# Cached keys turned on VectorE in 32x32 blocks, and pages laid out with four tokens to a partition

## The chip, the cores and the metric

The kernel runs on one core of a Trainium2 chip. The metric is the device time of one execution in microseconds (us). Three runs of the kernel before took 3032.96, 3034.32 and 3034.36 us, median 3034.32. The profiled execution, from which all rows below come, spans 3034.9 us, 0.6 us over that median.

## The reference

One hybrid decoder layer for two groups of requests: a prompt of 512 tokens, and 8 sample requests of 4 new tokens each that already have 4096 tokens in a paged cache. All is fp32. Only the attention of the sample requests over their cache is touched:

```python
# 16 query heads in 4 groups, head_dim 64; pages of 128 tokens x (4 x 64); 32 pages to a request
k_full = cache_k[page_table]                       # 8 requests x 4096 tokens
kmean  = mean(k_full over blocks of 256 tokens)    # 16 blocks
gate   = einsum('btcgd,bntcd->btcgn', q, kmean)    # for each query: the 3 best blocks
_, sel = top_k(gate, 3)
s_sel  = q . keys of the selected blocks * 64**-0.5
s_own  = q . k_new * 64**-0.5, causal              # the 4 new tokens
p      = softmax(concat(s_sel, s_own))
o      = p . (values of the same tokens)
mix    = concat(att, recurrent) @ w_out            # then layer norm, a gated ConvFFN, layer norm
```

The kernel computes the scores against all 4096 tokens, takes a block's gate as the sum of its scores, and masks the blocks that weren't selected.

## The kernel before, in words

**The stage.** The cached attention lies at about 969 to 1259 us of the 3035. Ahead of it stands the prompt's attention, behind it the rest of the output projection. The stage is written as a loop over `CACHE_SLOTS` = 43 slots on each of PE, ACT and DVE. A slot `t` below 32 covers four pages (512 tokens) of keys for two requests, `b` = 0 and 1; `divmod(t, 8)` gives the pair of requests and the group of four pages. The values of slot `v = t - V_FROM` (`V_FROM` = 10) follow ten slots later, when the softmax over a whole pair of requests is known.

**One slot, keys.** PE turns eight pages of keys so that the head dimension lies along the partitions (`turn_keys`, L1175: 16 transposes of 128x128 into PSUM banks 0 to 3). ACT copies the half of request 0 from PSUM to SBUF (L1929), DVE that of request 1 (L2675). PE multiplies: four matmuls of 32 query rows by 512 tokens (`scores`, L1261; each takes one 32-column strip of the array). ACT copies the scores from PSUM in halves of 256 tokens and sums them for the gates (`score_copy`, L1898), and DVE takes the maxima (`block_max`, L2633). After eight slots DVE forms selection and softmax terms (`softmax_terms`, L2641 to L2656) and ACT the exponentials (L1904).

**One slot, values.** PE turns the weights (`turn_weights`, L1287), ACT copies them (L1917), and PE multiplies 16 times by the value pages (`values`, L1304).

**Between them.** In 15 of the slots (`HALF_SLOT`, every second one from 11 to 35, and 7 and 38) PE computes half of the output projection for one tile of 128 columns (`half_tile`, L1222: 16 matmuls of 272 columns), which DVE adds to the residual (L2606). A sixteenth tile follows the loop.

**Loads.** The pages of step `s` (64 steps, keys and values interleaved, `PAGE_STEPS`) come by two queues: SP loads four pages for request 0, POOL four for request 1 (`load_pages`, L475 and L476). A page is one DMA of 128 KB, a token to a partition, 1 KB each. Buffer `s % 4` of the queue has to be free: the transposes of the keys or the last value matmul free it. SP also loads the weights of the half tiles (L574, 512 KB each) and, when the pages are done, those of the rest of the output projection (L587, for PE's L1363). At the program's start SP loads the prompt's input as four DMAs of 128 rows of 8 KB on all 128 partitions (L488), and then the sample's input as one DMA of 32 rows of 8 KB on partitions 0 to 31 (L489). The recurrent part's output for the sample tokens (`dec_out`) is loaded, before the stage, as 32 rows of 4 KB.

**Order.** Everything is written out by hand: each engine runs its instructions in the order of its loop, and semaphores join them. A matmul in fp32 is two instructions in the trace's counts.

Of the kernel before, what the change touches and what calls it, by code (L numbers as in the profile page):

```python
# [14 lines left out]
ALU = mybir.AluOpType  # L15
ACT = mybir.ActivationFunctionType
AX = mybir.AxisListType.X
# [100 lines left out]
def hybrid_layer_kernel(nc, x_prompt, x_sample, cache_k, cache_v, page_table, state_wkv, state_shift, state_conv,  # L118
# [5 lines left out]
    with ctx:  # L124
# [94 lines left out]
        def after(name, step, n, s):  # L219
# [10 lines left out]
                 "gn_mu_mm gn_sq gn_var_mm gn_root gn_ev rot_mm rope_ev rope_chain kvt_mm kvt_ev swap_mm qk_laid qsw_ev kvt_out "  # L230
                 "sc_mm max_ev pexp_ev pnorm_ev pt_mm pt_ev ao_mm ao_ev att_chain "
                 "page_in kt_ev_a kt_ev_d qk_mm sc_ev bmax_ev soft_ev pexpd_ev ptd_mm ptd_ev pv_mm oq_ev oqt_mm of_ev osw_mm dec_ev half_mm att_mm gn_chain")
# [36 lines left out]
        QBD = WORK[:, 0:512].rearrange("p (r b q) -> p r b q", r=2, b=DEC_BATCH)  # L269
        QSW = WORK[:, 512:768].rearrange("p (f n) -> p f n", n=N_DEC)  # L270
# [13 lines left out]
        SC_W = PAST_LEN + N_DEC  # L284
        SCR_AT = [[BIG[:, F0 + 512 * c:F0 + 512 * c + 512] for c in range(8)] + [BIG[:, F0 + PAST_LEN:F0 + SC_W]],
                  [BIG[:, (8 + c) * TOK:(8 + c) * TOK + SEQ] for c in range(4)] + [C[:, 640 + 512 * c:1152 + 512 * c] for c in range(4)] + [C[:, 2688:2688 + N_DEC]]]
        KTD = [[BIG[:, F0 + 4160 + 1024 * (2 * j + b):F0 + 5184 + 1024 * (2 * j + b)].rearrange("p (r n) -> p r n", n=512)
                for b in range(2)] for j in range(2)]
# [4 lines left out]
        DS = [BIG[:, o:o + 128] for o in (F0 + 9664, F0 + 9792)]  # L293
        GATE_S, KEEP_S, MAX_S, BIAS_S, SUM_S = ([x[:, 18 * j:18 * j + 17] for x in DS] for j in range(5))
        TOP_S, ALL_S, INV_S = ([x[:, 90 + j:91 + j] for x in DS] for j in range(3))
        RK = BIG[:, E0:E0 + 512].rearrange("p (c i j) -> p c i j", c=2, j=16)
# [142 lines left out]
        HALF_SLOT = [7, 11, 13, 15, 17, 19, 21, 23, 25, 27, 29, 31, 33, 35, 38]  # L439
# [23 lines left out]
        def load_pages(eng, b, fill=None):  # L463
# [4 lines left out]
            for s, kind, n in PAGE_STEPS:  # L468
# [267 lines left out]
        def _(pe):  # L736
# [427 lines left out]
            def turn_keys(t):  # L1164

                for b in BOTH:
                    j = page_buffer(K_STEP[t], b)
                    pe.wait_ge(page_landed[j], 64 * (K_STEP[t] // 4) + 64)
                    if t:
                        pe.wait_ge(S["kt_ev_d" if b else "kt_ev_a"], t)  # L1170
                    if b and t - 1 in HALF_SLOT:
                        pe.wait_ge(acc_free, IN_TILES + HALF_SLOT.index(t - 1) + 3)
                    for r in BOTH:
                        for g in range(4):
                            last = nc.tensor.transpose(ps[:, 2 * b + r, g * P:(g + 1) * P], pg[j][:, g, r * P:(r + 1) * P], ident)  # L1175
                    last.then_inc(page_free[j], 1)

            for q in range(8):
                a, b, v = 2 * q, 2 * q + 1, q // 2
                if q == 7:  # L1180
                    pe.wait_ge(S["max_ev"], 64)
                    turn_keys(0)
                if q == 0:
                    pe.wait_ge(S["rope_ev"], 10)
                    pe.wait_ge(S["gn_root"], 2 * PAIRS)
                    nc.tensor.matmul(ps[:, 7, 0:256], const("swap"), ZT[:, 0:8, SEQ:TOK], start=True, stop=True).then_inc(S["swap_mm"], 1)
# [14 lines left out]
                else:  # L1201
                    pe.wait_ge(S["qsw_ev"], 1)
# [9 lines left out]

            def half_tile(i):
# [4 lines left out]
                if i < 15:  # L1218
                    pe.wait_ge(S["kt_ev_d"], min(HALF_SLOT[i] + 1, 32))
# [6 lines left out]
            def turn_output(bp):  # L1226
                pe.wait_ge(S["oq_ev"], bp + 1)
                nc.tensor.transpose(ps[:, 6, 0:P], OQ, ident).then_inc(S["oqt_mm"], 1)
# [2385 lines left out]
```

## Time and profile before

| | us |
|---|---|
| median of three runs | 3034.32 |
| profiled execution: span | 3034.9 |
| PE busy | 2943.8 (97%) |
| DVE busy | 2002.2 (66%) |
| ACT busy | 834.3 (27%) |
| POOL busy | 298.2 (10%) |
| queue of SP and ACT: 278.66 MB | 29.7% of 16 DMA engines' span |
| queue of POOL: 40.52 MB | 4.3% |

PE is busy nearly throughout, at a granted clock of 0.990 on the mean. The stage in question is the one place where the DMA engines are busy too: four of the 40 slices, 910 to 1290 us among them, move about 280 GB/s, while the span's mean is 106 GB/s. So the span's shares say little of the stage; it has to be read by itself.

### The profile page before, as it was taken

What the parts mean: (1) busy time and instruction counts of PE and PEld (TensorE: products, weight loads), DVE (VectorE), ACT (ScalarE), POOL (GpSimd) and SP (SyncE); (2) the same over time, 40 slices, a digit from 0 to 9 for tenths busy, and PEclk for the clock granted to TensorE, in tenths of its full rate; (3) what the DMA queues carried; (4) which work ended last, traced back from release to release, by engine and by line L of the source; (5) the groups of instructions that cost most, each with busy time, mean ns of one, the idle gap of its engine ahead of it and who ended that gap; (6) DMA issues with size and microseconds to landing.
All of it is one profiled execution on the core that took longest, in us unless ns stands there. A gap on an engine that the chain in (4) does not pass through costs nothing.

```text
span 3034.9 us, 53524 instructions
## 1 busy us (share of the span) xinstructions
PE 2943.8 (97%) x20734; PEld 2397.7 (79%) x20734; DVE 2002.2 (66%) x3792; ACT 834.3 (27%) x1945; POOL 298.2 (10%) x520
## 2 busy tenths in 40 slices
PE   8999999999999999997999999999999999999997
PEld 7888788887775677786888888888888877878776
DVE  4444566658997433168666767667676689787887
ACT  1000144431328534113222222222222233222234
POOL 0000011100002555151000000000000000000002
PEclk9999999999999999998999999999999999999999
DMA  7332000013212999701323233232332335342221
GB/s 191 84 83 80 22 10 11 11 45 84 75 53 79 280 279 282 252 18 60 122 78 129 87 116 117 83 129 80 123 107 92 100 119 190 99 140 90 89 89 73
DMA packets 338065, 322.60 MB, mean 106 GB/s; under 512 B 20602, under 2 KB 323687, under 8 KB 336409
## 3 DMA queue, kind: packets, MB, share of 16 engines
q1 hardware_dynamic: 323284, 278.66, 29.7%
q0 software_dynamic: 14528, 40.52, 4.3%
q8 instruction: 166, 2.72, 0.4%
q14 instruction: 87, 0.70, 0.1%
HBM read 296.37 MB, written 22.74 MB: 105 GB/s over the span
## 4 chain that ended last, share of the span: by engine, by line
PE 82%; DVE 12%; issue 2%; ACT 2%; DMA 1%; POOL 0%; POOLq 0%; SPq 0%; DVEq 0%; ACTq 0%
PE ps L1393 46%; PE ps L853 11%; PE ps L922 7%; PE ps L1363 4%; PE ps L1222 4%; PE ps L777 2%; PE ps L1175 2%; PE ps L1304 1%; PE ps L1261 1%; ACT BIG L1836 1%; PE ps L1287 0%; DVE W L2480 0%; DVE BIG L2479 0%; DVE BIG L2481 0%; DVE W L2478 0%
## 5 line engine op out<-in xcount | busy, mean ns | idle before, releaser
L1393 PE MATMUL ps<-BIG,UA 128*128 128x272 f32 x2288 | 538.9, 393 | 0.4 <-ACT UV L2024 0.4
L1393 PEld LDWEIGHTS ps<-BIG,UA 128*128 128x128 f32 x2288 | 435.7, 190 | 89.3 <-issue 0.8
L1393 PE MATMUL ps<-XT,UA 128*128 128x272 f32 x1400 | 331.6, 393 | 0.0
L1393 PEld LDWEIGHTS ps<-XT,UA 128*128 128x128 f32 x1400 | 266.6, 190 | 54.3
L1393 PE MATMUL ps<-BIG,DA 128*128 128x272 f32 x1200 | 293.7, 393 | 9.7 <-ACT UV L2125 3.4
L1393 PEld LDWEIGHTS ps<-BIG,DA 128*128 128x128 f32 x1200 | 227.0, 190 | 59.5 <-issue 12.2
L777 PE MATMUL ps<-XT,W 128*128 128x272 f32 x768 | 180.4, 396 | 0.7 <-ACT W L1786 0.7
L777 PEld LDWEIGHTS ps<-XT,W 128*128 128x128 f32 x768 | 147.0, 192 | 34.8 <-issue 4.8
L922 PE MATMUL ps<-BIG 64*64 64x64 f32 (+1 forms) x3072 | 144.5, 233 | 13.1 <-issue 5.0
L922 PEld LDWEIGHTS ps<-BIG 64*64 64x64 f32 x3072 | 126.3, 137 | 25.7 <-issue 12.9
L3567 POOL COPY CVT<-GP 128x2 f32<-128x2 f32 x44 | 15.4, 350 | 1005.5 <-DVE GP L3018 822.7
L1393 PE MATMUL ps<-BIG 128*128 128x272 f32 x432 | 108.7, 393 | 0.1
L1393 PE MATMUL ps<-XT,BIG 128*128 128x272 f32 x360 | 90.7, 407 | 12.6 <-issue 8.1
L853 PE MATMUL ps<-BIG,W 128*128 128x272 f32 x416 | 99.8, 393 | 0.0
L853 PE MATMUL ps<-XT,W 128*128 128x272 f32 x416 | 99.8, 393 | 0.0
L1393 PE MATMUL ps<-XB,DA 128*128 128x272 f32 x384 | 96.4, 394 | 1.7 <-ACT BIG L2111 1.7
L853 PE MATMUL ps<-BIG,WORK 128*128 128x272 f32 x416 | 97.7, 393 | 0.0
L1393 PEld LDWEIGHTS ps<-BIG 128*128 128x128 f32 x432 | 81.9, 190 | 17.8 <-issue 1.3
L1393 PEld LDWEIGHTS ps<-XT,BIG 128*128 128x128 f32 x360 | 71.2, 199 | 29.0 <-issue 13.8
L853 PEld LDWEIGHTS ps<-XT,W 128*128 128x128 f32 x416 | 79.0, 190 | 16.8 <-issue 0.8
L853 PEld LDWEIGHTS ps<-BIG,W 128*128 128x128 f32 x416 | 79.0, 190 | 16.7 <-issue 0.8
L853 PEld LDWEIGHTS ps<-BIG,WORK 128*128 128x128 f32 x416 | 79.1, 190 | 16.4 <-issue 0.4
(657 smaller groups left out, 5389.4 us busy)
## 6 DMA issues: line engine op xcount, KB each, us to landing
BIG<-in_w_up_dram SPq DMA_DIRECT2D x176, 512.0 KB, 5.4
W<-in_w_in_dram SPq DMA_DIRECT2D x38, 1024.0 KB, 5.8
BIG<-in_w_down_dram SPq DMA_DIRECT2D x96, 384.0 KB, 3.9
W<-in_cache_k_dram SPq DMA_DIRECT2D x128, 128.0 KB, 3.6
W<-in_cache_k_dram POOLq DMA_DIRECT2D x128, 128.0 KB, 3.6
W<-in_cache_v_dram SPq DMA_DIRECT2D x128, 128.0 KB, 3.5
W<-in_cache_v_dram POOLq DMA_DIRECT2D x128, 128.0 KB, 3.5
h_keep<-H SPq DMA_DIRECT2D x22, 544.0 KB, 2.7
```

The lines of the kernel that those rows point to most:

```text
L777: last = nc.tensor.matmul(ps[0:width, 2 * acc + h, 0:HALF], wt[u][:, k, 0:width], XT[:, k, h * HALF:(h + 1) * HALF], start=k == 0, stop=k ...
L853: last = nc.tensor.matmul(ps[:, bank, 0:HALF], weights[:, k * P:(k + 1) * P], x[:, k], start=start and k == 0, stop=k == 7, skip_group_che ...
L922: last = nc.tensor.matmul(ps[heads[e ^ cross], bank, at:at + width], lhsT[heads[e]], rhs[heads[e]], start=start, stop=stop, skip_group_che ...
L1175: last = nc.tensor.transpose(ps[:, 2 * b + r, g * P:(g + 1) * P], pg[j][:, g, r * P:(r + 1) * P], ident)
L1222: last = nc.tensor.matmul(ps[:, acc + h, 0:HALF], WH[i % 4][:, k], ZT[:, ATT_TILES + k, h * HALF:(h + 1) * HALF], start=k == 0, stop=k == 7)
L1261: last = nc.tensor.matmul(ps[o:o + 32, 4, :], qb(r, 2 * bp + b), KTD[t % 2][b][:, r], start=True, stop=True, skip_group_check=True)
L1304: last = nc.tensor.matmul(ps[o:o + 32, 7, 0:P], PTD[c % 2][:, g * P + o:g * P + o + 32], pg[pair[b]][:, g, r * P:(r + 1) * P], start=(c == ...
L1363: last = nc.tensor.matmul(ps[:, 2 * (i % 2) + h, 0:HALF], wd[:, k, m * P:(m + 1) * P], ZT[:, k, h * HALF:(h + 1) * HALF], start=k == 0, st ...
L1393: last = nc.tensor.matmul(ps[:, bank, 0:HALF], weights[:, k], x[:, k], start=start and k == 0, stop=k == kc - 1, skip_group_check=not start)
L1836: nc.scalar.activation(x, x, ACT.Exp, bias=STAT[:, n % 3, i:i + 1], scale=-1.0, accum_out=STAT[:, 3 + n % 3, i:i + 1]).then_inc(S["pexp_ev ...
L3567: nc.gpsimd.tensor_copy(CVT[:, f, 0:2], gp[:, SEQ:SEQ + 2])
```

## The change

Pages are loaded with four tokens to a partition: page `g` of a step goes to partitions 32g to 32g+31 as rows of 4 KB, keys and values alike. Keys are turned by DVE alone, with one block transpose of 128x1024 for each request and slot, from SBUF to SBUF; the transpose frees the page buffer. PE's `turn_keys` and the two copies out of PSUM are gone. The scores of two slots are computed at once, by 64 matmuls of 32 query rows by 256 columns, each on a 32x32 tile of the array: 4 steps `k` over the head dimension, 2 requests, 2 pairs of groups `r`, 4 partition groups `g`, into PSUM banks 0 to 3. For these the queries are spread over the four partition groups (`spread_queries`, `sample_queries`, in two halves). The scores against the new tokens are computed early for all requests (`own_keys`, `own_scores`). The softmax terms of a pair of requests move from the end of its eighth slot to the next slot, ACT's exponentials behind the weights, and the half tiles one slot forward.

```diff
-        HALF_SLOT = [7, 11, 13, 15, 17, 19, 21, 23, 25, 27, 29, 31, 33, 35, 38]
+        HALF_SLOT = [6, 10, 12, 14, 16, 18, 20, 22, 24, 26, 28, 30, 32, 35, 38]
...
+        KTD = [BIG[:, F0 + 4160 + 2048 * b:F0 + 6208 + 2048 * b] for b in range(2)]
...
                 for g in range(4):
                     row = eng.value_load(pages[0:1, bass.ds((2 * bp + b) * N_PAGES + 4 * i + g, 1)])
-                    eng.dma_start(pg[j][:, g], (ck, cv)[kind][bass.ds(row, 1)].rearrange("a p n -> (a p) n")).then_inc(page_landed[j], 16)
+                    page = (ck, cv)[kind][bass.ds(row, 1)].rearrange("a (p j) n -> a p (j n)", j=4)
+                    eng.dma_start(pg[j][32 * g:32 * g + 32].rearrange("p j n -> p (j n)"), page).then_inc(page_landed[j], 16)
...
-            def turn_keys(t):
-
-                for b in BOTH:
-                    j = page_buffer(K_STEP[t], b)
-                    pe.wait_ge(page_landed[j], 64 * (K_STEP[t] // 4) + 64)
...
-                    for r in BOTH:
-                        for g in range(4):
-                            last = nc.tensor.transpose(ps[:, 2 * b + r, g * P:(g + 1) * P], pg[j][:, g, r * P:(r + 1) * P], ident)
-                    last.then_inc(page_free[j], 1)
+            def spread_queries(half, bank):
+
+                for k in range(4):
+                    for g in range(4):
+                        last = nc.tensor.matmul(ps[32 * g:32 * g + 32, bank, k * P:(k + 1) * P], ident[:, 32 * k:32 * k + 32],
+                                                ZT[:, 0:8, SEQ + 16 * half:SEQ + 16 * half + 16], start=True, stop=True, skip_group_check=True)
+                return last
...
             def half_tile(i):
...
-                if i < 15:
-                    pe.wait_ge(S["kt_ev_d"], min(HALF_SLOT[i] + 1, 32))
+                pe.wait_ge(S["sc_ev"], 4 + 4 * min(HALF_SLOT[i] // 2, 16) if i < 15 else 68)
...
-            def scores(t):
-
-                bp = t // 8
-                pe.wait_ge(S["kt_ev_a"], t + 1)
-                pe.wait_ge(S["kt_ev_d"], t + 1)
-                pe.wait_ge(S["sc_ev"], 2 * t + 4)
-                for b in BOTH:
-                    for r in BOTH:
-                        o = 32 * (2 * b + r)
-                        last = nc.tensor.matmul(ps[o:o + 32, 4, :], qb(r, 2 * bp + b), KTD[t % 2][b][:, r], start=True, stop=True,
-                                                skip_group_check=True)
-                last.then_inc(S["qk_mm"], 1)
...
+            def scores(n):
+
+                half = n // 8
+                for st in BOTH:
+                    for b in BOTH:
+                        step = K_STEP[2 * n + st]
+                        pe.wait_ge(page_free[page_buffer(step, b)], step // 4 + 2)
+                pe.wait_ge(S["sc_ev"], 4 * n + 4)
+                if 2 * n in HALF_SLOT:
+                    pe.wait_ge(acc_free, IN_TILES + HALF_SLOT.index(2 * n) + 3)
+                for k in range(4):
+                    for b in BOTH:
+                        for r in BOTH:
+                            o, h = 32 * (2 * b + r), 2 * r + k // 2
+                            keys = KTD[b].rearrange("p (j h c t) -> p h c j t", h=4, c=2, t=32)[:, h, k % 2]
+                            for g in range(4):
+                                rows = slice(32 * g, 32 * g + 32)
+                                last = nc.tensor.matmul(ps[o:o + 32, g, 0:256], QB[half][rows, n // 4 % 2 * 2 + b, h, k % 2], keys[rows],
+                                                        start=k == 0, stop=k == 3, skip_group_check=True)
                 last.then_inc(S["qk_mm"], 1)
...
             for t in range(CACHE_SLOTS):
                 v = t - V_FROM
-                if 0 < t < 32:
-                    turn_keys(t)
-                if t < 32 and t % 8:
-                    scores(t - 1)
...
                 if t in HALF_SLOT:
...
                     half_tile(HALF_SLOT.index(t))
+                if t < 32 and t % 2:
+                    scores(t // 2)
...
-                    nc.scalar.activation(KTD[t % 2][0], ps[:, 0:2, :], ACT.Copy).then_inc(S["kt_ev_a"], 1)
...
+            def sample_queries(half, spread):
+
+                to = QB_AT[half].rearrange("p (b h c v t f e) -> p b h c v t f e", b=4, h=4, c=2, v=2, t=4, f=2)
+                spread = spread.rearrange("p (k f b t) -> p k f b t", k=4, f=8, b=4)
+                for k in range(4):
+                    e, c = divmod(k, 2)
+                    for h in range(4):
+                        l = nc.vector.tensor_copy(to[:, :, h, c, h % 2, :, :, e].rearrange("p b t f -> p f b t"), spread[:, k, 2 * h:2 * h + 2])
+                l.then_inc(S["qk_laid"], 1)
...
             for t in range(CACHE_SLOTS):
                 v = t - V_FROM
+                if t < 32:
+                    step = K_STEP[t]
+                    if t > 1:
+                        dve.wait_ge(S["qk_mm"], t // 2)
+                    for b in range(2):
+                        j = page_buffer(step, b)
+                        dve.wait_ge(page_landed[j], 64 * (step // 4) + 64)
+                        nc.vector.transpose(KTD[b][:, 1024 * (t % 2):1024 * (t % 2) + 1024],
+                                            pg[j].rearrange("p j n -> p (j n)")).then_inc(page_free[j], 1)
...
+                if t < 32 and t % 8 in (3, 5, 7):
+                    block_max(t - 3)
+                    block_max(t - 2)
...
                 if t - 1 in HALF_SLOT:
                     half_tile(HALF_SLOT.index(t - 1))
-                if t < 32:
...
-                    nc.vector.tensor_copy(KTD[t % 2][1], ps[:, 2:4, :]).then_inc(S["kt_ev_d"], 1)
...
+            nc.gpsimd.memset(QB_AT[0], 0.0).then_inc(S["pair_pool"], 1)
```

How the instructions of PE stand in the middle of the stage, before: two slots, from one half tile (L1222) to the next (L1175 turns keys, L1261 is the scores, L1287 turns weights, L1304 is the values).

```order
L1222 MATMUL ps<-BIG 128x272 x16
L1175 MATMUL ps<-C,W 128x128 x16
L1261 MATMUL ps<-BIG,WORK 32x512 x4
L1287 MATMUL ps<-C,BIG 128x128 x4
L1304 MATMUL ps<-W,BIG 32x128 x16
L1175 MATMUL ps<-C,W 128x128 x16
L1261 MATMUL ps<-BIG,WORK 32x512 x4
L1287 MATMUL ps<-C,BIG 128x128 x4
L1304 MATMUL ps<-W,BIG 32x128 x16
L1222 MATMUL ps<-BIG,WORK 128x272 x16
```

And PE at the same place now (L1216 is the half tile, L1301 turns weights, L1318 is the values, L1287 the scores).

```order
L1216 MATMUL ps<-BIG,WORK 128x272 x16
L1301 MATMUL ps<-C,BIG 128x128 x4
L1318 MATMUL ps<-W,BIG 32x128 x16
L1287 MATMUL ps<-BIG 32x256 x64
L1301 MATMUL ps<-C,BIG 128x128 x4
L1318 MATMUL ps<-W,BIG 32x128 x16
L1216 MATMUL ps<-BIG,WORK 128x272 x16
```

32 transposes and 8 score matmuls have left the two slots, and 64 score matmuls of half the columns have come, once in two slots, between the values of the first and the weights of the second.

DVE at that place before, from one half tile's addition (L2606) to the next (L2675 copies turned keys, L2633 takes maxima).

```order
L2606 SCALAR_TENSOR_TENSOR XT<-XT,ps 128x544
L2675 COPY BIG<-ps 128x1024
L2633 TENSOR_REDUCE BIG<-BIG 128x2
L2675 COPY BIG<-ps 128x1024
L2633 TENSOR_REDUCE BIG<-BIG 128x2
```

And DVE now (L2617 is the addition, L2683 the block transposes, L2644 the maxima).

```order
L2617 SCALAR_TENSOR_TENSOR XT<-XT,ps 128x544
L2683 STREAM_TRANSPOSE BIG<-W 128x1024 x4
L2644 TENSOR_REDUCE BIG<-BIG 128x2 x2
L2617 SCALAR_TENSOR_TENSOR XT<-XT,ps 128x544
L2683 STREAM_TRANSPOSE BIG<-W 128x1024 x4
```

Two copies out of PSUM have become four block transposes between SBUF buffers, ahead of both slots' maxima.

## Rows read from the trace of the kernel before

**Rows 1.** Windows of the stage: busy us of each engine, granted clock, DMA share, GB/s.

```profile
core 0: us, PE busy (x) PEld busy (x) DVE busy (x) ACT busy (x) POOL busy (x), PEclk, DMA share, GB/s
969.00:1000.00 31.00, 28.91 (x223) 19.02 (x221) 17.68 (x47) 21.74 (x54) 15.25 (x28) 1.00 0.64 193
...
1040.00:1200.00 160.00, 158.18 (x1532) 118.67 (x1525) 56.18 (x115) 67.72 (x211) 82.00 (x151) 1.00 0.91 281
```

**Rows 2.** DMA queues, 1040 to 1200 us: packets, MB, share; issues: KB each, us to landing.

```profile
q1 hardware_dynamic: 32010, 25.09, 50.7%
q0 software_dynamic: 7153, 19.54, 39.9%
...
W<-in_cache_v_dram POOLq DMA_DIRECT2D x79, 128.0 KB, 3.6
```

**Rows 3.** Chain of waits in two slots: start us, us, what.

```profile
1114.93 7.53 PE ps L1222 x32
...
1124.43 0.99 PE ps L1261 x8
1125.43 0.59 PE ps L1287 x4
1126.02 1.01 PE ps L1304 x32
1127.03 1.90 PE ps L1175 x16
...
1132.44 0.66 PE ps L1222 x2
```

**Rows 4.** Waits, 1020 to 1243 us: total us, times, longest.

```profile
DVE XT L2606 <- PE ps L1222: 102.8, 14, 10.1
...
POOL W L476 <- issue: 78.5, 195, 2.9
```

**Rows 5.** Timeline of POOL, each row the issue of one page.

```profile
1019.74 0.55 POOL L476 DMA_DIRECT2D W<-in_cache_v_dram  x1 [7.92 <-PE ps L1175]
...
1022.75 0.55 POOL L476 DMA_DIRECT2D W<-in_cache_v_dram  x1 [0.37 <-issue]
1023.67 0.55 POOL L476 DMA_DIRECT2D W<-in_cache_k_dram  x1 [0.37 <-issue]
```

**Rows 6.** Groups of instructions, 969 to 1260 us: busy us, mean ns; idle before.

```profile
L2675 DVE COPY BIG<-ps 128x1024 f32<-128x1024 f32 x32 | 39.2, 1225 | 54.2 <-PE ps L1175 49.3 <-ACT BIG L1841 4.9
L2633 DVE TENSOR_REDUCE BIG<-BIG 128x2 f32<-128x512 f32 x24 | 16.1, 677 | 1.8 <-ACT BIG L1898 1.8
L2606 DVE SCALAR_TENSOR_TENSOR XT<-XT,ps 128x544 f32<-128x544 f32 x16 | 11.5, 722 | 106.0 <-PE ps L1222 106.0
...
L2578 DVE TENSOR_SCALAR BIG<-BIG,WORK 128x512 f32<-128x512 f32 x3 | 1.4, 482 | 0.0
...
L2537 DVE COPY WORK<-BIG 64x32 f32<-64x32 f32 x4 | 0.7, 188 | 0.0
...
L1898 ACT ACTIVATE BIG<-ps 128x256 f32<-128x256 f32 x48 | 17.9, 380 | 17.6 <-PE ps L1261 16.1 <-PE ps L1274 1.4
```

**Rows 7.** Timeline of SP's queue: the issue of x_sample's load.

```profile
3.42 0.45 SPq L489 DMA_DIRECT2D BIG<-in_x_sample_dram  x1
```

**Rows 8.** Windows of x_prompt's load, then x_sample's (columns as in Rows 1).

```profile
10.00:13.00 3.00, 3.00 (x27) 3.00 (x26) 2.08 (x3) 1.59 (x3) 0.00 (x0) 1.00 0.99 421
13.40:14.30 0.90, 0.47 (x5) 0.23 (x3) 0.72 (x2) 0.60 (x1) 0.00 (x0) 1.00 1.00 198
```

**Rows 9.** DMA issues, 940 to 970 us: count, KB each, us to landing.

```profile
W<-in_cache_k_dram POOLq DMA_DIRECT2D x9, 128.0 KB, 3.1
...
WORK<-dec_out POOLq DMA_DIRECT2D x1, 128.0 KB, 4.2
```

**Rows 10.** Timeline of SP's queue at the stage's end.

```profile
1208.51 31.85 SPq L476 DMA_DIRECT2D W<-in_cache_v_dram  x28
1243.26 6.06 SPq L587 DMA_DIRECT2D W<-in_w_out_dram  x4
```

More of the change, by code:

```diff
@@ L1265, in own_scores @@
[L1265 to L1274 removed]
+            pe.wait_ge(S["max_ev"], 64)
@@ new lines, in _, with own_keys, own_scores @@
+            pe.wait_ge(S["qk_laid"], 2)
+            def own_keys():
+                for k in range(4):
+                    last = nc.tensor.matmul(ps[0:32, 6, 64 * k:64 * k + 64], ident[:, 32 * k:32 * k + 32], ZT[:, 8:10, SEQ:TOK],
+                                            start=True, stop=True, skip_group_check=True)
+                last.then_inc(S["own_mm"], 1)
+            def own_scores(half):
+                if half == 0:
+                    pe.wait_ge(S["own_ev"], 1)
+                else:
+                    pe.wait_ge(S["qk_laid"], 3)
+                for i in BOTH:
+                    for b in BOTH:
+                        for r in BOTH:
+                            o = 32 * (2 * b + r)
+                            for k in range(4):
+                                last = nc.tensor.matmul(ps[o:o + 32, 6, N_DEC * i:N_DEC * (i + 1)], QB[half][0:32, 2 * i + b, 2 * r + k // 2, k % 2],
+                                                        KOWN[:, k, r], start=k == 0, stop=k == 3, skip_group_check=True)
+                last.then_inc(S["own_mm"], 1)
@@ L1285, in turn_weights @@
                     pe.wait_ge(S["ptd_ev"], 9 * bp + c + (c > 0))
-                for g in range(4):
-                    last = nc.tensor.transpose(ps[:, 5, g * P:(g + 1) * P], SCR_AT[bp % 2][c][:, g * P:(g + 1) * P], ident)
+                for j in range(4):
+                    last = nc.tensor.transpose(ps[:, 5, j * P:(j + 1) * P], SCR_AT[bp % 2][c][:, j * P:(j + 1) * P], ident)
                 last.then_inc(S["ptd_mm"], 1)
@@ L1940, in _ @@
                         block_exp(t // 8 - 1, n)
-                if 0 <= v < 32:
-                    weights(v)
-                if t < 32 and t % 8 == 7:
+                if t < 32 and t % 2:
+                    score_copy(t - 1)
                     score_copy(t)
@@ L2615, in sample_norm @@
                     dve.wait_ge(S["ot_mm"], 1)
[L2616 removed]
+                    nc.vector.tensor_copy(o8, eight(ps[:, 4, 0:256])).then_inc(S["ot_ev"], 1)
                 elif step == 1:
@@ new lines, in _ @@
+                if t == 0:
+                    dve.wait_ge(S["own_mm"], 1)
+                    nc.vector.tensor_copy(KOWN.rearrange("p k r n -> p (k r n)"), ps[0:32, 6, 0:256]).then_inc(S["own_ev"], 1)
+                if t in (1, 4):
+                    half = t // 4
+                    own = OWN[:, 64 * half:64 * half + 64]
+                    dve.wait_ge(S["own_mm"], 2 * half + 2)
+                    nc.vector.tensor_tensor(own, ps[:, 6, 0:64], own, ALU.add).then_inc(S["own_ev"], 1)
+                    if half == 0:
+                        link(nc.vector.memset(QB_AT[1], 0.0))
```

178 lines of the change are left out of this document (77 added, 101 removed).

## The prediction

> **What bounds the kernel now.** I read the windows of the stage first [rows 1]. From 1040 to 1200 us PE is busy 158.18 of 160 us at a granted clock of 1.00, so PE bounds the stage. DMA stands close behind it: a share of 0.91 at 281 GB/s, which at a share of 1 would be 281 / 0.91 = 309 GB/s. The two queues agree with that: SP's moves 25.09 MB in 50.7% of 160 us, 309 GB/s, and POOL's 19.54 MB in 39.9%, 306 GB/s [rows 2]. DVE with 56 and ACT with 68 us have room.
>
> The chain of waits shows what PE does [rows 3]: from one half tile at 1114.93 to the next at 1132.44 it is PE throughout, 17.5 us per two slots. One half tile takes 7.53; of each slot, turning keys takes 1.90, scores 0.99, turning weights 0.59, values 1.01. The waits say the same from the other side [rows 4]: DVE stands 102.8 us for half tiles, while POOL's queue mostly waits for nothing but its own issuing, 195 times. One of its pages follows the last after 1023.67 - 1022.75 = 0.92 us [rows 5]. Two slots need 16 pages from POOL (two steps of keys, two of values, four pages each), 14.7 us, so POOL alone keeps two slots from being shorter than that.
>
> **The change on PE.** Gone per two slots: 2 x 1.90 + 2 x 0.99 = 5.8 us. New: 64 score matmuls, X. No 16-fold tiling stands in the trace. The row of scores before has four matmuls of 512 columns, on four strips at once, in 0.99 us [rows 3]. A matmul of 256 columns takes half of that, 0.50. If all 16 tiles run at once, 64 matmuls are four rounds: X = 2.0 us. If only four run at once, as in that row, it is 16 rounds: X = 7.9. Between them: the values' row has 32 instructions in 1.01 us, 0.032 each, and 128 instructions at that pace are 4.0 us. I take 2.0, since the 16 matmuls that stand next to each other in the order use 16 different tiles and the bank of each partition group is its own; both ends stay for the range. PE then needs 7.53 + 2 x (0.59 + 1.01) + 2.0 = 12.7 us per two slots where it needed 17.5; with X = 4.0 it is 14.7, with 7.9 it is 18.6.
>
> **The change on DVE and ACT.** Gone per slot: a copy of 1.23 us from DVE [rows 6] and one of about that size from ACT. New per slot: two block transposes of 128x1024. No row shows one. A DVE copy of the same shape out of PSUM takes 1.23; from SBUF, 128x512 takes 0.48 [rows 6], so 1024 columns would take at least 0.96; a pass there and one back would be 2 x 1.23 = 2.45. I take 1.23, the row of the same shape. That makes 4 x 1.23 = 4.9 us per two slots, and 2 x 0.68 for the maxima and 0.72 for the half tile's addition come to 7.0 [rows 6]. There is one pair of buffers for turned keys, so the transposes wait for the last score matmuls, and behind them on DVE stand the maxima and the addition that frees PE's banks. Their cover is PE's half tile, weights and values, 7.53 + 2 x 1.60 = 10.7 us: 7.0 hides, and at 2.45 a transpose (11.9) 1.2 us per two slots would show, still below the 17.5 of before. So I cost DVE and ACT at nothing in the middle of the stage.
>
> In the first ten slots there are no values and hardly a half tile, so that cover is gone: transposes 4.9, scores 2.0 and the four copies of scores (380 ns each [rows 6], longer with their sums) follow each other, some 9 us per two slots. Before, ten slots took the 51 us from 969 to 1020 less a half tile of 7.5, so 8.7 per two slots, with the DMA engines free for a third of the time (share 0.64 from 969 to 1000 [rows 1]). `sample_queries` has 32 small copies where 16 were, 0.19 us each [rows 6]: +3 us on DVE, half of it in an early slot, and a memset of 128x1024 comes to DVE and one to POOL, 1 us each by the 128x512 row. `own_scores`, done early, leaves the ends of the pairs of requests. I take 0 for all this, between -5 and +5.
>
> **What is late next: the pages.** Their number, size and order on both queues stay; POOL's issuing stays. What changes is where they land: 32 partitions at a time. The trace has one load of that shape in large: x_sample, 32 rows of 8 KB [rows 7]. While it lands the engines are fully busy (share 1.00) and move 198 GB/s; as busy (share 0.99), x_prompt's load on 128 partitions, of the same row size, moves 421 [rows 8]. That is about half, and some of the 198 is due to small packets behind it. A single transfer of the pages' new shape, 32 rows of 4 KB, landed 4.2 us after its issue where a page of the old shape on the same queue took 3.1 [rows 9]. So a transfer into 32 partitions goes at about 212 GB/s, half of x_prompt's rate.
>
> The Trainium skill's page "SBUF — State Buffer", section "Door 1: The DMA port swizzle (why [64,N] ≈ [32,N])", gives the same halves a cause: partitions 0 to 63 reach eight of SBUF's 16 DMA ports, 64 to 127 the other eight. It states 189 GB/s for 32 partitions at 1 MiB, near the 198 of the row.
>
> Here two queues run, each going through the page places 0, 1, 2, 3. If what is in flight always shares one place's limit, the rate is 212. If it never does, nothing slows the queues and it is at least the 309 of now. No row shows which places share a limit, nor two such transfers at once; I take even odds in bytes, the mean of 1/212 and 1/309, which is 251 GB/s. From 1019.74 on, the first page of step 12 [rows 5], there are 52 steps of 1.049 MB and 12 half-tile loads of 0.524 MB to come, 60.8 MB. Before, the last of them was followed by the next weights at 1243.26 [rows 10]: 223.5 us, 272 GB/s, PE's pace. At 251 GB/s they take 242 us: **+19 us**. PE would need 11 x 12.7 for slots 10 to 31, and for the rest 31 as before (223.5 - 11 x 17.5), 171 us, and POOL's issuing 208 x 0.92 = 191, so DMA ends last. The break-even is 272 GB/s.
>
> **Sum.** The profiled execution spans 3034.9, 0.6 over the median. 3034.9 + 19 + 0 for the early slots gives **3054 us**. The stage stands alone in time (PE's output projection waits for its end), so what it loses is lost whole.
>
> **Rivals.**
>
> A, the limit throughout. Both queues go through the places in the same order, and one that is ahead waits for buffers that PE or DVE frees for both within a microsecond or two. Then the rate is 212: 60.8 / 0.212 = 287 us, +64, 3099. Against it: the queues' paces differ (SP issues 28 pages in 31.85 us, 1.14 each, at the stage's end [rows 10], POOL one in 0.92), so the places drift against each other. Chance 18%, for 3080 and above. The Trainium skill's page "SBUF — State Buffer", section "Can I just issue two DMAs to hit both halves?", speaks for this rival: two transfers at once, one to partition 0 and one to 64, gained only 6% over one. No row here shows two such transfers; 1.06 x 212 = 225 GB/s would make 270 us, +47, about 3081.
>
> B, the other side: faster. The engines drift apart until one half takes what the other doesn't, and 4 KB rows cost less overhead than 1 KB rows; the rate stays at 309 or more. Then 60.8 / 0.309 = 197 us, and POOL's 191 stands next: -26 us, 3008 to 3012; from 272 GB/s on it is a gain. For it: several pages lie in each queue at a time (an issue every 0.92 us, a landing after 3.6 [rows 2, 5]), to different places. Against it: two queues that both run at 309 of 309 leave no slack for any meeting. Chance 28%, most of it between 3008 and 3028.
>
> C, the tiles or transposes are late instead. With X = 7.9 PE needs 18.6 per two slots, 1.1 x 11 = 12 us more than before, and in the first ten slots 6 us per two slots, 30 in all, less what overlaps with the pages there: 3034.9 + 12 + 20 = 3067. It decides from X = 6.8 on, where PE is back at 17.5. Chance 10%.
>
> That the change doesn't do what it says, with keys still turned on PE, is excluded by the order: no transposes of 128x128 stand there.
>
> **How the numbers follow.** Forecast, a rate between 225 and 268 GB/s, 44%; A 18%; B 28%; C 10%. The forecast's own range is 3038 to 3080. For 8 in 10 I go from 3012 (B's better part) to 3085 (A's nearer part). A measurement of this kernel tells about 0.2%, 6 us, from no change. Faster: B's 28% and a little of the forecast's upper rates, 0.31. Slower: A, C and most of the forecast, 0.61. The band between has 0.08.
>
> **What would show it.** In the profile after, PE should have gaps in front of the values (L1318) or DVE in front of the transposes (L2683), released by the page DMAs; DMA share near 1 with fewer GB/s than 281 from 1040 on; median time to landing of a page above 3.6 us [rows 2]. Score matmuls: 64 (128 instructions) in about 2.0 us; 4.0 or 7.9 shows the other bounds. A transpose near 1.23 us. Wrong would be: 300 GB/s or more in the stage with the output projection's L1363 beginning before 1259 us (B), or PE at 100% there (C), or landing times that don't change.

## The result and the profile after

The changed kernel takes 3090.97 us (median of 4 runs, 3089.10 to 3100.84) against 3033.99: a ratio of 1.0196, 95% interval 1.0182 to 1.0209, slower by 57 us. The forecast was 3054 with a range up to 3085: right in its direction and in the resource, too small by two thirds. (In the diff ahead one view is misprinted: the kernel's page is rearranged to "(a p) (j n)".)

The profiled execution spans 3087.4 us, 52.5 more than before. First its windows, with the columns of [rows 1].

```profile
969.00:1000.00 31.00, 22.12 (x366) 14.15 (x368) 19.80 (x56) 14.10 (x39) 9.62 (x20) 0.77 0.50 138
...
1040.00:1200.00 160.00, 130.39 (x1940) 98.21 (x1915) 68.01 (x108) 41.93 (x165) 65.14 (x134) 0.88 1.02 242
```

PE's 158 busy us of 160 have become 130, at a granted clock of 0.88, and the DMA engines are full: a share of 1.02 moves 242 GB/s, where 0.91 moved 281 before. The bound has gone from PE to the pages. The same stretch in the view of the DMA queues, answering to [rows 2]:

```profile
q1 hardware_dynamic: 14576, 21.30, 56.9%
q0 software_dynamic: 6251, 17.08, 44.2%
...
W<-in_cache_v_dram POOLq DMA_DIRECT2D x68, 128.0 KB, 8.3
```

Both queues move less in more of the engines' time, and a page lands 8.3 us after its issue instead of 3.6. The waits from 960 to 1320 us (us in total, times, longest) show who stands for it, beside [rows 4]:

```profile
POOL W L478 <- issue: 106.4, 228, 5.6
...
POOL W L478 <- DVE BIG L2683: 77.8, 21, 11.1
DVE BIG L2683 <- PE ps L1287: 69.8, 15, 10.3
...
DVE BIG L2683 <- DMA W<-in_cache_k_dram: 41.5, 10, 10.3
...
PE ps L1318 <- DMA W<-in_cache_v_dram: 11.7, 6, 3.4
```

DVE's transposes wait 41.5 us for key pages and PE's values 11.7 us for value pages. POOL's queue waits for buffers that the transposes free. And the chain of waits, from 1110 to 1140 us, where before it was PE throughout [rows 3]:

```profile
1098.49 11.98 DMA W<-in_cache_v_dram
...
1115.35 9.20 PE ps L1216 x32
...
1132.52 7.78 DMA W<-in_cache_v_dram
```

It goes through landings of value pages of 12.0 and 7.8 us, and a half tile takes 9.2 us instead of 7.53.

**Where the 52.5 us lie.** Four points in time divide the stage. The first is POOL's first page, in its timeline before and then after (start us, us, what, idle time before):

```profile
962.38 0.58 POOL L476 DMA_DIRECT2D W<-in_cache_k_dram  x1 [1.47 <-issue]
...
960.03 0.49 POOL L478 DMA_DIRECT2D W<-in_cache_k_dram  x1 [1.50 <-issue]
```

The second is POOL's first value page (step 12), in the changed kernel:

```profile
1030.45 0.49 POOL L478 DMA_DIRECT2D W<-in_cache_v_dram  x1 [6.22 <-DVE BIG L2683]
```

The third is SP's next weights behind its last page, in the timeline of its queue:

```profile
1288.56 11.80 SPq L589 DMA_DIRECT2D W<-in_w_out_dram  x4
```

The fourth is the first matmul of the output projection (L1382), in PE's timeline, with what leads up to it:

```profile
1292.78 1.71 PE L1318 MATMUL ps<-W,BIG 128*32 128x128 f32 x32 [2.18 <-DMA W<-in_cache_v_dram]
1297.92 1.94 PE L1318 MATMUL ps<-W,BIG 128*32 128x128 f32 x32 [3.44 <-DMA W<-in_cache_v_dram]
...
1301.25 10.21 PE L1216 MATMUL ps<-BIG,WORK 128*128 128x272 f32 x32
...
1314.62 5.77 PE L1382 MATMUL ps<-BIG,W 128*128 128x272 f32 x24 [2.93 <-DVE BIG L2610]
```

And PE's last half tile and first matmul of the output projection (L1363) in the kernel before:

```profile
1248.25 7.51 PE L1222 MATMUL ps<-BIG,WORK 128*128 128x272 f32 x32
...
1258.90 3.57 PE L1363 MATMUL ps<-BIG,W 128*128 128x272 f32 x9 [2.92 <-DVE BIG L2599]
```

Step 12 comes at 1030.45 instead of 1019.74 [rows 5], 10.7 later, though POOL's first page of the stage went out 2.3 us earlier: the early slots lose 13.0. (That start tells nothing: in runs that differ from the changed kernel only in how the pages are loaded it lies between 961.65 and 965.50.) From there to the end of the pages it is 258.1 us instead of 223.5 [rows 5, 10]: +34.6, and 60.8 MB in 258.1 us are 236 GB/s. From there to the output projection it is 26.1 instead of 15.6: +10.4. The last values wait twice for pages, and the last half tile takes 10.21 us. The sum is -2.3 + 13.0 + 34.6 + 10.4 = 55.7; behind the stage 3.2 come back.

The 236 GB/s are a mean. The same 258.1 us in three windows, the first and the last sixth by themselves:

```profile
1030.45:1073.47 43.02, 30.51 (x564) 23.34 (x565) 20.92 (x31) 13.30 (x55) 17.90 (x37) 0.86 0.88 219
1073.47:1245.54 172.07, 143.09 (x2131) 107.05 (x2133) 68.96 (x124) 42.90 (x167) 69.87 (x143) 0.86 1.05 247
1245.54:1288.56 43.02, 37.51 (x386) 29.70 (x379) 9.66 (x36) 13.54 (x47) 13.24 (x27) 0.92 0.88 195
```

With the DMA engines full the pages move at 247 GB/s. In the two end pieces the engines aren't full, and the rate is 219 and 195.

### The profile page after: what moved, and what is told of

It is laid out like the page before. It is cut to its first block, busy times and chain, and to the rows that moved or that the text cites. A ratio compares the mean times of both kernels' runs of the same rounds, so it can differ in the third digit from the quotient of the medians.

```text
span 3087.4 us, 56343 instructions
## 1 busy us (share of the span) xinstructions
PE 2930.0 (95%) x22180; PEld 2383.2 (77%) x22180; DVE 2037.3 (66%) x3839; ACT 803.5 (26%) x1913; POOL 284.8 (9%) x521
## 4 chain that ended last, share of the span: by engine, by line
PE 79%; DVE 12%; issue 3%; ACT 2%; DMA 2%; SPq 1%; POOL 0%; POOLq 0%; DVEq 0%; ACTq 0%
PE ps L1412 45%; PE ps L855 11%; PE ps L924 7%; PE ps L1382 4%; PE ps L1216 3%; PE ps L779 2%; PE ps L1287 1%; DMA W<-in_cache_v_dram 1%; PE ps L1318 1%; ACT BIG L1855 1%; DVE W L2495 0%; DVE BIG L2494 0%; DVE BIG L2496 0%; DVE W L2493 0%; DVE BIG L2683 0%
## 5 line engine op out<-in xcount | busy, mean ns | idle before, releaser
L2683 DVE STREAM_TRANSPOSE BIG<-W 128x1024 f32<-128x1024 f32 x64 | 75.6, 1221 | 117.4 <-PE ps L1287 69.8
```

What stands on the lines that cost most here:

```text
L2683: nc.vector.transpose(KTD[b][:, 1024 * (t % 2):1024 * (t % 2) + 1024], pg[j].rearrange("p j n -> p (j n)")).then_inc(page_free[j], 1)
```

## The experiments

Ratios are to runs of the kernel before on the same chip, 95% intervals behind them.

**The page layout alone, in the kernel before.**

```diff
-                    eng.dma_start(pg[j][:, g], (ck, cv)[kind][bass.ds(row, 1)].rearrange("a p n -> (a p) n")).then_inc(page_landed[j], 16)
+                    page = (ck, cv)[kind][bass.ds(row, 1)].rearrange("a (p j) n -> (a p) (j n)", j=4)
+                    eng.dma_start(pg[j][32 * g:32 * g + 32].rearrange("p j n -> p (j n)"), page).then_inc(page_landed[j], 16)
```

> The kernel before with one edit: pages are loaded as in the changed kernel, 32 partitions with rows of 4 KB. (Tokens then stand in other places, so a block's gate sums other tokens; the amount of work is the same.) Theory 1, where the pages land limits their rate: from step 12 on 60.8 MB at the 236 to 242 GB/s seen in the changed kernel take 251 to 258 us instead of 223.5, so +28 to +35, and some 5 more in the early slots: 3062 to 3074 us. Rival 2, the new order of DVE and PE (transposes that wait for the last scores, buffers freed late) costs the time: no change, 3034 within 6. Rival 3, rows of 4 KB with two rows to a DMA engine are slow wherever they land: as theory 1.

Measured: 3063.82 us, ratio 1.0111 (1.009 to 1.0133). Its window, same columns as above:

```profile
1040.00:1200.00 160.00, 150.05 (x1401) 112.65 (x1400) 50.62 (x101) 61.51 (x188) 68.03 (x139) 0.99 1.06 257
```

With PE's old work untouched, the loads alone fill the DMA engines (1.06) at 257 GB/s and PE waits for them. Step 12 and the weights behind the pages:

```profile
1019.07 0.49 POOL L477 DMA_DIRECT2D W<-in_cache_v_dram  x1 [8.15 <-PE ps L1176]
...
1260.41 11.35 SPq L588 DMA_DIRECT2D W<-in_w_out_dram  x4
```

From the one to the other it is 241.3 us, 252 GB/s: 17.8 more than before, where the changed kernel has 34.6. From there to the output projection (1285.15) it is 24.7, 9.1 more than before. So the layout alone, without the new computing, costs 32 us by the medians. Rival 2 has a part in the rest: with the new computing the DMA engines stand at a share of 0.88 in the first and the last sixth of the stretch, with the old at 1.05 and 0.95.

**The changed computing with the old pages.**

```diff
-                    page = (ck, cv)[kind][bass.ds(row, 1)].rearrange("a (p j) n -> (a p) (j n)", j=4)
-                    eng.dma_start(pg[j][32 * g:32 * g + 32].rearrange("p j n -> p (j n)"), page).then_inc(page_landed[j], 16)
+                    eng.dma_start(pg[j][:, g], (ck, cv)[kind][bass.ds(row, 1)].rearrange("a p n -> (a p) n")).then_inc(page_landed[j], 16)
...
-                    block = SCR_AT[bp % 2][c].rearrange("p (j g x) -> p g j x", j=4, g=4)[:, 2 * k:2 * k + 2]
-                    nc.scalar.activation(block, ps[:, 2 * k:2 * k + 2, cols].rearrange("p g (j x) -> p g j x", j=4), ACT.Copy,
+                    block = SCR_AT[bp % 2][c].rearrange("p (j g x) -> p g j x", j=4, g=4)[:, :, 2 * k:2 * k + 2]
+                    nc.scalar.activation(block, ps[:, 0:4, cols].rearrange("p g (j x) -> p g j x", j=4)[:, :, 2 * k:2 * k + 2], ACT.Copy,
...
```

> The changed kernel with the pages loaded as before, one token to a partition in rows of 1 KB on all 128 partitions; the turned keys of a block then stand in other columns, and the copies, maxima and exponentials of a block take those. Theory 1: the rate returns to 281 GB/s or more, and POOL's 191 us from step 12 on is next: 3034 - 26 to 3034 - 10, so 3008 to 3024 us; early slots still some us slow. Rival 2: 3080 to 3091, as the changed kernel. Rival 3: as theory 1.

Measured: 3043.98 us, ratio 1.0048 (1.0025 to 1.0071). The layout is worth 47 us of the 57 by the medians, 45 by the ratios; but the gain that I expected behind it isn't there. Its window from 1040 to 1200 us:

```profile
1040.00:1200.00 160.00, 143.39 (x2412) 110.01 (x2381) 80.12 (x133) 51.33 (x202) 86.63 (x159) 0.96 0.94 291
```

POOL's issue of step 12 in its timeline:

```profile
1031.34 0.55 POOL L477 DMA_DIRECT2D W<-in_cache_v_dram  x1 [7.52 <-DVE BIG L2682]
```

And SP's next weights behind the pages in that of its queue:

```profile
1249.63 7.59 SPq L588 DMA_DIRECT2D W<-in_w_out_dram  x4
```

The pages run at 291 GB/s again, and the output projection follows 15.65 us behind their end (1265.28), as before: the 10.4 us of the end go with the layout too. From step 12 on it is 218.3 us, 5.2 better than before. But step 12 comes 11.6 us late, as in the changed kernel, so the early loss has another cause. In the chain of waits from 1110 to 1150 us stand only POOL's issues, one page each 0.90 us. POOL's waits from 1031.3 to 1250 us:

```profile
POOL W L477 <- issue: 81.0, 199, 2.9
...
POOL W L477 <- DVE BIG L2682: 21.0, 6, 7.5
...
POOL W L477 <- PE ps L1317: 8.8, 3, 4.6
```

208 issues at 0.90 are 187 us of the 218, and 29.8 are waits for buffers. The DMA engines have no room either: from 1120 to 1150 us they stand at a share of 0.99 and 309 GB/s. PE's saving ended against both.

**POOL's pages in another order.**

```diff
-                for g in range(4):
+                for g in ((2, 3, 0, 1) if b else range(4)):
```

> The changed kernel, but POOL's queue loads the four pages of a step in the order 2, 3, 0, 1, SP's in 0, 1, 2, 3. Theory 1a, partitions 0 to 63 share one limit and 64 to 127 another, and the queues get in each other's way where they meet on one half: a higher rate, 260 to 300 GB/s, 3040 to 3070 us. Theory 1b, each transfer is limited by its own 32 partitions or 32 rows, whatever the other does: unchanged, 3085 to 3097. Rivals 2 and 3: unchanged.

Measured: 3099.70 us, ratio 1.022 (1.0201 to 1.0238): no gain, rather a loss. From 1040 to 1200 us:

```profile
1040.00:1200.00 160.00, 125.41 (x1961) 93.67 (x1965) 63.91 (x102) 40.89 (x161) 62.98 (x129) 0.85 1.03 232
```

Queues whose orders are set on opposite halves move 232 GB/s, no more than queues with the same order. If they keep step, then what limits the pages isn't that the two queues meet; that they keep step the trace doesn't show.

**Rows of 4 KB, spread.**

```diff
-                    eng.dma_start(pg[j][32 * g:32 * g + 32].rearrange("p j n -> p (j n)"), page).then_inc(page_landed[j], 16)
+                    eng.dma_start(pg[j][g:128:4].rearrange("p j n -> p (j n)"), page).then_inc(page_landed[j], 16)
```

> The changed kernel, but page g of a step goes to partitions g, g+4, g+8 and so on: still 32 rows of 4 KB, two to a DMA engine, spread over the whole 128. (Tokens of four pages then mix in a block; the amount of work is the same.) Theory 1, the narrow strip of partitions is the limit: the rate returns to 281 GB/s or more, 3005 to 3024 us. Rival 3, long rows or two rows to a DMA engine: unchanged, 3085 to 3097. Rival 2: unchanged.

Measured: 3058.06 us, ratio 1.0088 (1.0071 to 1.0105), 33 us better than the changed kernel. The window from 1040 to 1200 us:

```profile
1040.00:1200.00 160.00, 140.70 (x2272) 108.84 (x2273) 75.45 (x116) 47.64 (x188) 78.66 (x150) 0.93 0.86 274
```

The DMA issues there (count, KB each, us to landing):

```profile
W<-in_cache_k_dram SPq DMA_DIRECT2D x76, 128.0 KB, 3.8
W<-in_cache_k_dram POOLq DMA_DIRECT2D x76, 128.0 KB, 3.5
```

A share of 0.86 at 274 GB/s is 274 / 0.86 = 319 at a share of 1: rows of 4 KB are as good as 1 KB rows when they land on all partitions. As the limit of the rate rival 3 falls, and the narrow strip is worth 33 us of the 57. But the time is above the expected 3024, for the reason seen with the old pages, and 14 us above those. Of the 14 some 5 lie between step 12 and the end of the pages (223.1 us against 218.3), and 9 at the stage's end, where the last values wait 4.95 us for a page and the last half tile takes 10.03 us. From the pages' end to the output projection it is 24.5 us here, so the 10.4 us of the end aren't the narrow strip's. They go with the 4 KB rows: all seven runs that load them have 24.4 to 26.1 us there, all five with the old rows 15.6 or 15.7. In the seven, POOL issues its last page 1.1 us behind SP's first weights for the output projection, four loads of 1 MB; in the five, 1.6 us ahead of them. That POOL's last page then shares the DMA engines with these weights would explain its late landing; no run moves the weights alone, so this is argued and not shown.

**Every second partition of one half.**

```diff
-                    eng.dma_start(pg[j][32 * g:32 * g + 32].rearrange("p j n -> p (j n)"), page).then_inc(page_landed[j], 16)
+                    eng.dma_start(pg[j][64 * (g // 2) + g % 2:64 * (g // 2) + 64:2].rearrange("p j n -> p (j n)"), page).then_inc(page_landed[j], 16)
```

> The changed kernel, but a page's 32 rows of 4 KB go to every second partition of one half: pages 0 and 1 to partitions 0 to 63, pages 2 and 3 to 64 to 127 (tokens of two pages mix; the work is the same). It stands between the changed kernel (32 neighbouring partitions, 3091 us) and the rows spread over all 128 (3058). If the 64 partitions of a half share one limit, it is like the changed kernel: 240 GB/s, 3083 to 3099. If a strip of 32 is the limit, twice the strips give most of the rate back: 265 GB/s or more, 3058 to 3070.

Measured: 3088.68 us, ratio 1.018 (1.0163 to 1.0197). Its window from 1040 to 1200 us:

```profile
1040.00:1200.00 160.00, 125.34 (x2012) 94.47 (x2013) 64.16 (x104) 40.57 (x162) 63.94 (x128) 0.89 1.01 234
```

Twice the span of partitions, within one half, gives nothing: 234 GB/s. So the limit is the half, 0 to 63 or 64 to 127, and not the strip. The Trainium skill's page "SBUF — State Buffer", section "Door 1: The DMA port swizzle (why [64,N] ≈ [32,N])", says this of 32 and 64 partitions, and the two runs agree with it: 242 and 234 GB/s, against 274 at a share of only 0.86 over all 128. No run put a page on 64 partitions across the middle, so the place of the border is not shown here.

**Only POOL's pages in strips.**

```diff
-                    eng.dma_start(pg[j][32 * g:32 * g + 32].rearrange("p j n -> p (j n)"), page).then_inc(page_landed[j], 16)
+                    eng.dma_start((pg[j][32 * g:32 * g + 32] if b else pg[j][g:128:4]).rearrange("p j n -> p (j n)"), page).then_inc(page_landed[j], 16)
```

> The changed kernel with SP's pages spread over all 128 partitions (rows of 4 KB, every fourth partition) and POOL's still in strips of 32: half of the page bytes with the suspected limit. (SP's tokens mix; the work is the same.) If the strips limit whoever writes them, about half the loss goes: 3070 to 3078. If the two queues fight over the strips and one alone fills them without loss, nearly all goes: 3058 to 3066. If the loss isn't in the strips: 3091.

Measured: 3084.20 us, ratio 1.0168 (1.0151 to 1.0185): 26 of the 33 us between the spread rows and the strips are lost with half of the page bytes in strips, a time between those of the first theory and the third. Landing times from 1040 to 1200 us:

```profile
W<-in_cache_k_dram POOLq DMA_DIRECT2D x71, 128.0 KB, 7.1
...
W<-in_cache_k_dram SPq DMA_DIRECT2D x69, 128.0 KB, 7.8
```

SP's pages, which are spread, land after 7.8 us, where they took 3.8 when POOL's were spread too. The queues in the same window (packets, MB, share), here and then with both spread:

```profile
q1 hardware_dynamic: 15076, 21.92, 55.2%
q0 software_dynamic: 6547, 17.90, 45.1%
...
q1 hardware_dynamic: 16431, 24.06, 47.2%
q0 software_dynamic: 7116, 19.42, 37.8%
```

SP's queue (q1) moves 21.92 MB in 55.2% of 160 us, 248 GB/s at a share of 1, and POOL's in strips the same 248; with both spread it was 319 and 321. So a page in a strip doesn't only wait for itself: the other queue's wide pages become as slow as it is, on the DMA engines that both share. That would also be why another order didn't help, and it fits the Trainium skill's sentence in "SBUF — State Buffer", section "Can I just issue two DMAs to hit both halves?", that two transfers serialise.

**The early slots.** The score matmuls of the pairs of slots 4 and 5, 6 and 7, and 8 and 9 in the changed kernel's timeline:

```profile
1010.04 4.07 PE L1287 MATMUL ps<-BIG 32*32 32x256 f32 x128 [5.95 <-DVE BIG L2683]
...
1024.34 2.74 PE L1287 MATMUL ps<-BIG 32*32 32x256 f32 x128 [0.90 <-DVE XT L2617]
1036.41 4.37 PE L1287 MATMUL ps<-BIG 32*32 32x256 f32 x128 [9.32 <-DVE BIG L2683]
```

The windows of the second and third, columns as above:

```profile
1024.40:1027.00 2.60, 2.60 (x128) 1.78 (x128) 0.00 (x0) 0.00 (x0) 0.00 (x0) 1.00 0.99 297
1036.50:1040.50 4.00, 4.00 (x128) 2.63 (x128) 0.00 (x0) 0.00 (x0) 1.96 (x4) 0.50 0.70 209
```

PE waits 5.95 and 9.32 us for the transposes, and the scores behind these waits take 4.07 and 4.37 us instead of 2.74. The last of them ran at a granted clock of 0.50, 1.2 instead of 2.4 GHz, the first at 0.61 (1010.1 to 1014.1 us); behind the half tile they run at 1.00. Part of the longer wait is the change's new order: DVE forms the softmax terms of the first pair of requests from 1030.57 to 1033.79 us, ahead of slot 9's transposes. To test the chain, the old-pages kernel with short transposes in ten slots:

```diff
+                        cut = 32 if t < 10 else 1024
-                        nc.vector.transpose(KTD[b][:, 1024 * (t % 2):1024 * (t % 2) + 1024],
-                                            pg[j].rearrange("p j n -> p (j n)")).then_inc(page_free[j], 1)
+                        nc.vector.transpose(KTD[b][:, 1024 * (t % 2):1024 * (t % 2) + cut],
+                                            pg[j].rearrange("p j n -> p (j n)")[:, 0:cut]).then_inc(page_free[j], 1)
```

> The kernel with the pages as before and the changed computing (3044 us, 12 over the kernel before), with the block transposes of slots 0 to 9 cut from 128x1024 to 128x32 (these keys are left unturned for the rest). If the first ten slots are one chain of transposes, scores at the lower clock and copies, 5 pairs of slots lose up to 4.5 us each: 3021 to 3032. If the early loss is the pages or PE alone: 3040 to 3048.

Measured: 3027.62 us, ratio 0.9977 (0.9961 to 0.9993), 16 below the same kernel with whole transposes. Step 12 and the weights behind the pages:

```profile
1025.35 0.55 POOL L477 DMA_DIRECT2D W<-in_cache_v_dram  x1 [7.80 <-DVE BIG L2683]
...
1235.28 7.82 SPq L588 DMA_DIRECT2D W<-in_w_out_dram  x4
```

Step 12 stands 61.3 us behind POOL's first page (964.08). With whole transposes it was 71.1, in the kernel before 57.4: 9.8 of the 13.8 us that the early slots lose with old pages come back. The rest of the gain lies behind step 12, 209.9 us instead of 218.3. So most of the early loss is the chain; 3.9 us of it are left over, and no run shows their cause.

Then the same work without the wait: a second pair of buffers for the turned keys of slots 2, 3, 6 and 7, in memory that is free by then (the third half tile's weights wait for it).

```diff
+        KTD_ALT = [C[:, 640:2688], WORK[:, 1024:3072]]
+        turned_keys = lambda n: KTD_ALT if n in (1, 3) else KTD
...
-                    if t > 1:
-                        dve.wait_ge(S["qk_mm"], t // 2)
+                    if t == 2:
+                        dve.wait_ge(S["ao_mm"], 8)
+                        dve.wait_ge(S["kvt_out"], 160)
+                    if t > 3:
+                        dve.wait_ge(S["qk_mm"], t // 2 if t > 9 else t // 2 - 1)
...
```

> The kernel with the pages as before and the changed computing (3044 us), with a second pair of buffers for turned keys in the slots 2, 3, 6 and 7, so that DVE need not wait there for the last scores. If the first ten slots' loss is the chain of transposes and scores on one pair of buffers, most of the 16 us that shorter transposes gave come back with the whole work done: 3026 to 3036. If the transposes cost for another reason (their own time, the pages' landing): 3040 to 3048.

Measured: 3039.04 us, ratio 1.0016 (1.0006 to 1.0025) instead of 1.0048: 5 (by the medians) to 10 us (by the ratios) back, less than expected. POOL's step 12 in its timeline:

```profile
1026.44 0.55 POOL L479 DMA_DIRECT2D W<-in_cache_v_dram  x1 [6.59 <-DVE BIG L2688]
```

Step 12 is issued 4.9 us earlier than with one pair of buffers, still 6.7 later than in the kernel before. Counted from POOL's first page (961.36) it is 65.1 us, against 71.1 and 57.4.

With the order changed as well (DVE turns the pages of both slots of a pair ahead of the softmax terms):

```diff
-                if t < 32:
-                    step = K_STEP[t]
+                if t < 32 and t % 8 != 1 or t == 1:
+                    turn_pages(t)
+                if t % 8 == 0 and 0 < t < 32:
+                    turn_pages(t + 1)
...
```

> As the run with second buffers, and DVE turns the pages of both slots of a pair before it forms the softmax terms of a pair of requests (slots 8, 16, 24), so that scores don't wait behind them, as they do for 9.4 us in slot 9. If those waits are on the path, another 3 to 8 us: 3020 to 3032. If pages or POOL's issuing take them up: as the run before, within 3.

Measured: 3037.09 us, ratio 1.0017 (1.0007 to 1.0026), the same as without. In the profiled executions the wait of slot 9 goes from 8.1 to 1.9 us, and from step 12 to the weights behind the pages it is 212.4 us (1030.41 to 1242.79) instead of 218.8. But the stage began 4.0 us later there, and eleven runs of each don't tell the two apart. From 1040 to 1200 us the DMA engines stand at a share of 0.99 and 313 GB/s, so they are full again. No version that was run with its whole work beats the kernel before.

Last, the second buffers in the changed kernel with its narrow pages (the edit of the second buffers, alone):

> The changed kernel itself, pages in strips of 32 partitions, with the second buffers alone. If the early slots' loss and the slow pages are two separate terms, 8 to 13 us come off 3091: 3077 to 3083. If the slow pages bound the early slots as well, within 3 of 3091.

Measured: 3094.46 us, ratio 1.0199 (1.0185 to 1.0213), no gain. Step 12 in POOL's timeline:

```profile
1026.44 0.49 POOL L480 DMA_DIRECT2D W<-in_cache_v_dram  x1 [6.75 <-DVE BIG L2689]
```

And the weights behind the pages in that of SP's queue:

```profile
1294.78 11.57 SPq L592 DMA_DIRECT2D W<-in_w_out_dram  x4
```

Step 12 comes 4.0 us earlier than in the changed kernel, and the pages end 6.2 us later: 268.3 us for the same 60.8 MB. With the narrow pages the early slots' gain, such as the second buffers give it, is given back at the pages.

## Why the prediction was right and where it was wrong

**What is late next: right.** PE's two slots became shorter, and the pages with their 32 partitions became the bound. The share near 1 with fewer GB/s than 281, the longer landings and the gaps ahead of transposes and values all stand in the trace. The two runs that exchange only the layout show it: by the medians +32 us in the old kernel, -47 in the new one.

**The rate over the stretch: the largest step that failed.** I took even odds in bytes between 212 and 309 GB/s, since transfers that land in different places would not slow each other, got 251, held it over all 60.8 MB and had +19 us. Measured were 236 on the mean and +34.6. Two things are wrong in this step.

The reason is wrong. With only POOL's pages in strips, SP's spread pages moved at 248 GB/s at full share instead of 319, and landed after 7.8 us instead of 3.8: a narrow page slows both queues, so it matters little where the other queue's pages go. Rival A, the limit throughout, was the better mechanism; it had 18%. Its 212 was too low by a tenth: the full stretch moves 247 GB/s at a share of 1.05, 235 at a share of 1. The half-tile loads, 6.3 of the 60.8 MB, land on all partitions, but even at 309 GB/s they would raise 212 only to 219; what makes up the rest no run shows. (The half behind the 212 was read from a poor window, in which 317 of 334 packets are under 512 B. It holds all the same: in the trace a single row of 8 KB takes 309 ns in x_prompt's load and up to 633 in x_sample's.) That my 251 comes within 2% of the 247 is luck, since the odds that gave it don't hold.

The length over which I held it is wrong too. The DMA engines are full only in the middle; the first and the last sixth run at 219 and 195 GB/s. At 247 their bytes would take 14 us less, nearly all of the 16 by which 258.1 exceeds my 242. With the old computing the same pages take 241.3, as I had it. So the missing 16 us come in only when the new computing meets the narrow pages. In the first sixth stands the 9.32 us wait of slot 9, in the last are the slots with values alone; what makes either of them slow no run shows.

**The end of the stage: missing from the sum.** I counted the pages up to the last issue and nothing behind it. 10.4 us lie there: the last two values wait for pages, and the half tile behind them takes 10.21 us at a mean granted clock of 0.73 (1301.3 to 1311.3 us) where it took 7.51 at 1.00. It goes away with the old pages (15.65 us again) and stays with spread rows of 4 KB (24.5), so it belongs to the row layout and not to the narrow landing.

**The early slots: 0 expected, between -5 and +5; measured +13.0.** The chain of transposes, scores and copies was named but sized at 9 us per two slots with scores of 2.0. The rows show 4.1 and 4.4 behind waits of 6 and 9 us, at a granted clock of 0.61 and 0.50, and two slots take 12 to 14 us (1010.04 to 1024.34 to 1036.41, a half tile in the first). Short transposes gave 9.8 us of this back with the old pages. In the changed kernel itself the second buffers took 5.5 us of it away (64.9 us from POOL's first page to step 12 instead of 70.4) and the end didn't move.

The three misses are 15.6, 13.0 and 10.4 us; the start of the stage and what follows it take 5.5 off, and the profiled span is 3087.4 instead of 3054. The rate alone, at its measured +34.6, would have given 3070, which my range held. The two terms that I had at nothing carried the time beyond it.

**PE and DVE in the middle: right enough.** X was expected at 2.0 with ends at 4.0 and 7.9; it is 2.74 at full clock. By the prediction's 0.50 us for one matmul that is 64 x 0.50 / 2.74, some 12 of the 16 tiles at once on the mean, and rival C is out. A transpose takes 1221 ns (1.23 expected). PE's work for two slots is then 7.53 + 2 x 1.60 + 2.74 = 13.5 us instead of 17.5. The transposes are hidden in the middle, as forecast: with the old pages the profile shows no wait of PE for them from 1040 to 1200 us. But this saving is worth little. With the old pages it gained only 5.2 us from step 12 on, where I had put rival B's gain at 26, because POOL's issues and its waits for buffers fill 217 of those 218 us.

## What to carry to other kernels

When a change alters which partitions a transfer lands on, look for a load of that shape in the trace, and don't average its rate with the wide one's on the ground that the transfers land apart: here wide pages beside narrow ones were as slow as these. Ask as well in which parts of the stage the DMA engines will be full, and what lies behind the last load. Take work off the bounding engine only after computing the next bound; here the 4 us that PE saved per two slots stood behind pages at 0.91 of the DMA engines' time and a queue at 14.7 of 17.5 us. PE can lose granted clock where it begins to wait: behind waits of 6 and 9 us its scores ran at 0.61 and 0.50 and took 4.1 and 4.4 us instead of 2.7.

## What the runs showed of the hardware that was not expected

A queue whose pages were spread over all partitions landed them in 7.8 us instead of 3.8, and moved 248 GB/s at full share instead of 319, when the other queue's went to one half each. 32 rows of 4 KB to every fourth partition moved 274 GB/s at a share of 0.86, which is 319 at full share, and to every second partition of one half 234 at 1.01. 64 matmuls of 32x32 by 256 columns in fp32 took 2.74 us at a granted clock of 1.00 and 4.37 at 0.50, so at half the clock they took 1.6 times as long and not twice.
